# Two transformer blocks on one core: modulation pieces in packed column groups, branch gates computed ahead of the merge, and their places in the order of TensorE

### What is the reference?

```python
z = xn @ w_in                                  # q, k, v, o, gates, glu, latents, and gts (3 x 1024)
g = jax.nn.sigmoid(gts).reshape(B, S, 3, D)
merged = g[..., 0, :] * y_a + g[..., 1, :] * y_b + g[..., 2, :] * y_c
return merged @ w_out
```

```python
mod = silu(c) @ w_ada + b_ada                  # 1024 -> 6 x 1024
sh1, sc1, g1, sh2, sc2, g2 = jnp.split(mod, 6, axis=-1)
h = rms_norm(x, norm1_w) * (1.0 + sc1) + sh1
x = x + g1 * token_mixer(h, ...)               # gated delta rule and HGRN2
h = rms_norm(x, norm2_w) * (1.0 + sc2) + sh2
x = x + g2 * moe(h, ...)                       # 64 experts, 8 per token, and a shared one
```

### Which lines change?

1. **Modulation in four column groups.** `modulate()` now takes two pieces. The eight k-blocks go to four groups of 32 stationary columns, two after another in each, so the product holds four partial sums in four groups of 32 partitions. ACT copies it (`read_parts`), TensorE adds the groups and turns the result at once with a column `quarters` that is 1 at partitions 0, 32, 64 and 96 (`turn_modulation`, for two pairs), and ACT copies 8 columns (`read_modulation`). DVE's reads with `diagonal` are gone.
2. **All gate pieces before the merge.** They are plain fp32 (`feature_major`, or `half_of` for one half), `feature_major_by_parts` is gone. ACT copies each to `branch_gate(i, j)` and makes the sigmoids in place in three passes before the merge, plus those of g31 and g32 from the bank.
3. **Places.** The 8 pairs of the first mixer stand among the projections. g00 stands where TensorE waited for the latents; g01, g02, g10 after the convolution's sum; halves of g11 around the first scores; g12 to g22 in halves in attention; g30 to g32 in the memory. Attention scores run two heads ahead.
4. **Ring.** During the first mixer the stream uses 9 slots; slots 9 to 11 hold the branch gates. After it the 12 slots are used in the order `LATER`.
5. **Second mixer.** Two pairs before x is turned and their turning behind it, two pairs while the keys are normed and their turning before T0, none after the solve or `oA1`; the gate rows run before `o_ready` is waited for, and `mod_ready` is set earlier.

The core of the diff:

```diff
+N_MIX1, MIX1_SLOTS = 59, 9
+LATER = [(N_MIX1 - 9 + i) % 9 for i in range(5)] + [9, 10, 11] + [(N_MIX1 - 4 + i) % 9 for i in range(4)]
+def slot_of(n):
+    return n % MIX1_SLOTS if n < N_MIX1 else LATER[(n - N_MIX1) % SLOTS]
...
+        def branch_gate(i, j):
+            return ring[MIX1_SLOTS + i].ap()[:, 512 * j:512 * (j + 1)]
+        ada_parts = gmod[:, D:2 * D]
+        quarters = small[:, 248:249]
...
+            def half_of(name, b):
+                w = cols(piece(name) if b == 0 else ring[slot_of(order.index(name))].ap(), 0, KD, S)
+                ps = fill(name) if b == 0 else held(name)
+                for k in range(KD):
+                    last = pe.matmul(ps[:, b * S:(b + 1) * S], w[:, k, b * P:(b + 1) * P], xnT[:, k, :],
+                                     start=(k == 0), stop=(k == KD - 1))
+                if b:
+                    release(last, name)
...
+            def modulate():
+                q = modulated[0]
+                modulated[0] += 1
+                for b in range(2):
+                    w = cols(piece(f"ada{2 * q + b}"), 0, KD, S)
+                    if b == 0:
+                        ps = fill(f"ada_parts{q}")
+                    for kk in range(2):
+                        for j in range(4):
+                            k = 4 * kk + j
+                            last = pe.matmul(ps[32 * j:32 * (j + 1), b * S:(b + 1) * S],
+                                             cact[:, k:k + 1].to_broadcast([P, 32]), w[:, k, :],
+                                             start=(kk == 0), stop=(kk == 1))
+                    release(last, f"ada_parts{q}" if b else None)
+            def turn_modulation(n):
+                for q in (2 * n, 2 * n + 1):
+                    pe.wait_ge(*was_emptied(f"ada_parts{q}"))
+                ps = fill(f"mod{n}")
+                for c in range(8):
+                    last = pe.matmul(ps[:, c:c + 1], ada_parts[:, c * P:(c + 1) * P], quarters,
+                                     start=True, stop=True)
+                complete(last, f"mod{n}")
...
             for i in range(4):
                 token_major(f"vo{i}", 256)
+                if i % 2 == 0:
+                    modulate()
+                if i == 1:
+                    turn_modulation(2)
+            feature_major("g00")
+            modulate()
             pe.wait_ge(sem("latents_normed"), 1)
...
-            modulate(6)
+            feature_major("g01")
+            feature_major("g02")
+            feature_major("g10")
...
+            half_of("g11", 0)
+            pe.wait_ge(sem("headsT_ready"), 4)
+            score(0)
+            score(1)
+            half_of("g11", 1)
...
             for h in range(CH):
-                complete(last, f"sc{h}")
-                if h % 2:
-                    modulate(1)
-                if h:
-                    attend(h - 1)
+                turn_probs(h)
+                if h + 2 < CH:
+                    score(h + 2)
+                half_of(("g12", "g20", "g21", "g22")[h // 2], h % 2)
+                attend(h)
...
                 complete(last, f"kq{h}")
+                if h in (1, 2):
+                    half_of("g30", h - 1)
                 if h:
-                    modulate(1)
                     memory(h - 1)
-            modulate(1)
+            feature_major("g31")
             memory(AH - 1)
-            modulate(2)
+            feature_major("g32")
...
-            modulate(2)
-            turn_x("xV", 3)
+            modulate()
+            modulate()
+            turn_x("xV", 3, lambda: turn_modulation(4))
...
-            modulate(3)
+            modulate()
+            modulate()
             pe.wait_ge(sem("qk_unit"), 1)
...
+            turn_modulation(5)
             for half in range(2):
                 pe.wait_ge(sem("U_ready"), half + 1)
...
-            modulate(1)
             pe.wait_ge(sem("vb_ready"), 1)
...
-            modulate(2)
-            pe.wait_ge(sem("o_ready"), 1)
...
             pe.wait_ge(sem("mod_ready"), 1)
...
                 complete(last, f"gate_rows{g}")
+            pe.wait_ge(sem("o_ready"), 1)
+            for t in range(TT):
+                for half in range(2):
+                    turn(f"oo{t}{half}", [(o_t[:, t, (4 * half + i) * P:(4 * half + i + 1) * P], P)
...
+            def read_parts(q):
+                act.wait_ge(*full(f"ada_parts{q}"))
+                act.activation(ada_parts[:, 512 * (q % 2):512 * (q % 2 + 1)], held(f"ada_parts{q}"),
+                               ACT.Copy).then_inc(emptied(f"ada_parts{q}"), 1)
...
+            for n in range(N_MIX1):
+                if n >= MIX1_SLOTS:
+                    sp.wait_ge(piece_used, n + 1 - MIX1_SLOTS)
+                sp.dma_start(ring[slot_of(n)].ap(), stream_in[n]).then_inc(landed[slot_of(n)], 16)
+            for m in range(SLOTS):
+                if m < 5:
+                    sp.wait_ge(piece_used, N_MIX1 - 9 + m + 1)
+                elif m < 8:
+                    sp.wait_ge(sem("merged_ready"), 4)
+                else:
+                    sp.wait_ge(piece_used, N_MIX1 - 4 + (m - 8) + 1)
+                n = N_MIX1 + m
+                sp.dma_start(ring[slot_of(n)].ap(), stream_in[n]).then_inc(landed[slot_of(n)], 16)
```

More of the change, by code:

```diff
@@ L469, in project, with score, turn_probs @@
                     release(last, f"{name}11" if q == 3 else None)
-            def attend(h):
+            def score(h):
+                ps = fill(f"sc{h}")
+                for t in range(TT):
+                    last = pe.matmul(ps[:, t * S:(t + 1) * S], qkT[0:CQK, h, t * P:(t + 1) * P],
+                                     qkT[0:CQK, CH + h, :], start=True, stop=True)
+                complete(last, f"sc{h}")
+            def turn_probs(h):
                 pe.wait_ge(sem("probs_ready"), h + 1)
@@ L500, in _ @@
             modulated = [0]
-            def modulate(count):
-                for _ in range(count):
-                    name = f"ada{modulated[0]}"
-                    modulated[0] += 1
-                    w = cols(piece(name), 0, KD, S)
-                    ps = fill(name)
-                    for k in range(KD):
-                        last = pe.matmul(ps[:, 0:S], cact[:, k:k + 1].to_broadcast([P, P]), w[:, k, :],
-                                         start=(k == 0), stop=(k == KD - 1))
-                    release(last, name)
+            def modulate():
[20 more added lines that the diff above has]
+                complete(last, f"mod{n}")
             pe.wait_ge(inputs_landed, 48)
@@ L1210, in _ @@
             inverse_root(qkrs, qkss, CQK).then_inc(sem("head_rstd"), 1)
-            act.wait_ge(sem("conv_centred"), 1)
-            act.activation(usq, uc, ACT.Square).then_inc(sem("conv_squared"), 1)
-            act.wait_ge(*full("conv_var"))
-            steps.link(act.activation(usq[:, 0, :], held("conv_var")[:, 0:S], ACT.Ln, scale=1.0 / BW,
-                                      bias=C("eps")))
-            steps.link(act.activation(usq[:, 0, :], usq[:, 0, :], ACT.Exp, scale=-0.5))
-            act.nop().then_inc(emptied("conv_var"), 1)
-            act.nop().then_inc(sem("conv_rstd"), 1)
-            for g in range(4):
+            read_gate(1, 0)
+            read_gate(2, 0)
+            read_gate(0, 1)
+            for g in (0, 2, 1, 3):
                 for t in range(TT):
@@ new lines, in conv_affine, with score_max @@
+            def conv_affine():
+                dve.wait_ge(sem("conv_rstd"), 1)
+                steps.link(tt(uc, uc, usq[:, 0:1, :].to_broadcast([P, 4, S]), ALU.mult))
+                for j in range(4):
+                    steps.mark(ts(uc[:, j, :], uc[:, j, :], V("ln_g", j, j + 1), V("ln_b", j, j + 1),
+                                  ALU.mult, ALU.add))
+                steps.settle()
+                dve.nop().then_inc(sem("conv_affine"), 1)
+            def score_max(h):
+                dve.wait_ge(*full(f"sc{h}"))
+                steps.link(dve.tensor_reduce(smax[:, 2 * h:2 * h + 2], cols(held(f"sc{h}"), 0, TT, S),
+                                             AX.X, ALU.max))
+                ts(smax[:, 2 * h:2 * h + 2], smax[:, 2 * h:2 * h + 2], -CQK ** -0.5, None,
+                   ALU.mult).then_inc(sem("score_max"), 1)
@@ new lines, in _ @@
+            for h in range(2):
+                score_max(h)
+            for h in range(CH):
+                dve.wait_ge(sem("probs_summed"), h + 1)
+                steps.link(dve.reciprocal(ssum[:, 2 * h:2 * h + 2], ssum[:, 2 * h:2 * h + 2]))
+                steps.link(tt(prob[h % 2], prob[h % 2], spread(ssum[:, 2 * h:2 * h + 2], S), ALU.mult))
+                dve.nop().then_inc(sem("probs_ready"), 1)
+                if h + 2 < CH:
+                    score_max(h + 2)
+                if h == 1:
+                    conv_affine()
```

273 lines of the change are left out of this document (134 added, 139 removed).

### What does the profiler show before the change?

One profiled execution on the slowest core, in us unless ns is written; L12 is line 12 of the kernel. 1 busy time (PEld: TensorE's weight loads), 2 busy tenths in 40 slices (PEclk: granted clock), 3 DMA queues, 4 the chain that ended last, 5 costly groups with the idle time before them and its releaser, 6 DMA issues.

```text
span 2021.5 us, 24853 instructions
## 1 busy us (share of the span) xinstructions
PE 1844.8 (91%) x9050; PEld 955.7 (47%) x9050; DVE 517.8 (26%) x1153; ACT 302.2 (15%) x613; POOL 27.5 (1%) x37
## 2 busy tenths in 40 slices
PE   6988889978899999989999999998889999999996
PEld 5867579843222222222222248988554444444442
DVE  1826354221000000000000022754362222222222
ACT  1123222101000000000000022142222212221221
POOL 0000000000000000000000000002000000000000
PEclk9989899979999999999999999989989999999999
DMA  8444245526999999999999974310059999999995
GB/s 370 164 145 167 72 151 188 195 83 261 421 422 421 422 422 422 421 422 422 422 421 421 422 301 162 121 70 1 3 218 419 414 406 416 405 410 410 411 411 229
DMA packets 84178, 610.75 MB, mean 302 GB/s; under 512 B 9328, under 2 KB 9328, under 8 KB 10096
## 3 DMA queue, kind: packets, MB, share of 16 engines
q1 hardware_dynamic: 83936, 608.91, 74.4%
q10 hardware_dynamic: 144, 0.52, 0.1%
HBM read 702.72 MB, written 1.05 MB: 348 GB/s over the span
## 4 chain that ended last, share of the span: by engine, by line
PE 70%; DMA 19%; DVE 5%; ACT 3%; issue 2%; SPq 1%; DVEq 0%; ACTq 0%
PE bank L728 16%; DMA piece<-stream 16%; PE bank L1041 9%; PE bank L430 7%; PE bank L1052 5%; PE bank L420 4%; PE bank L1018 3%; DMA piece<-experts 3%; PE bank L464 3%; PE bank L511 3%; PE bank L443 3%; PE bank L1067 2%; PE bank L643 2%; PE bank L705 2%; PE bank L411 1%
## 5 line engine op out<-in xcount | busy, mean ns | idle before, releaser
L705 PE MATMUL bank<-piece,work 128*32 128x512 f32 x1536 | 311.5, 598 | 49.7 <-DMA piece<-stream 46.5
L728 PE MATMUL bank<-piece,work 128*32 128x512 f32 x768 | 332.2, 592 | 10.7 <-DMA piece<-stream 10.1
L1041 PE MATMUL bank<-piece,work 128*32 128x512 f32 (+1 forms) x1536 | 226.6, 594 | 0.9 <-issue 0.9
L728 PEld LDWEIGHTS bank<-piece,work 128*32 128x32 f32 x768 | 83.1, 110 | 258.9 <-issue 258.0
L705 PEld LDWEIGHTS bank<-piece,work 128*32 128x32 f32 x1536 | 72.6, 109 | 261.4 <-issue 133.0
L430 PE MATMUL bank<-xnT,piece 128*128 128x256 f32 x672 | 148.8, 383 | 0.0
L430 PEld LDWEIGHTS bank<-xnT,piece 128*128 128x128 f32 x672 | 128.7, 192 | 18.4 <-issue 0.8
L1041 PEld LDWEIGHTS bank<-piece,work 128*32 128x32 f32 (+1 forms) x1536 | 67.4, 119 | 142.4 <-issue 141.2
L1052 PE MATMUL bank<-piece,work 128*32 128x512 f32 (+1 forms) x768 | 123.5, 600 | 6.6 <-DVE work_r L2326 3.4
L1917 DVE COPY work<-bank 128x384 f32<-128x384 f32 x16 | 8.9, 558 | 367.7 <-PE bank L716 367.7
L1320 ACT ACTIVATE work<-bank 96x512 f32<-96x512 f32 x16 | 9.5, 593 | 588.8 <-PE bank L705 588.8
(11 more groups left out here) (380 smaller groups left out, 1667.8 us busy)
## 6 DMA issues: line engine op xcount, KB each, us to landing
piece<-stream SPq DMA_DIRECT2D x379, 1024.0 KB
piece<-experts SPq DMA_DIRECT2D x288, 1024.0 KB
cst<-const_pack SPq DMA_DIRECT2D x1, 1105.0 KB, 7.1
x_t<-x SPq DMA_DIRECT2D x1, 1024.0 KB, 4.9
result<-xn_t SPq DMA_DIRECT2D x2, 512.0 KB, 2.6
vec<-vec_pack SPq DMA_DIRECT2D x1, 598.5 KB, 8.1
gmod<-final_w ACTq DMA_DIRECT2D x1, 512.0 KB, 3.6
```

The source lines that it names most:

```text
L705: last = pe.matmul(bank[2 * m + i % 2][CAP * t:CAP * (t + 1), :], xe[i % 2][:, k, :], w[:, c, :], start=(k == 0), stop=(k == KD - 1))
L728: last = pe.matmul(bank[4 + half][CAP * j:CAP * (j + 1), :], hid1T[j % 2][:, f % 4, f // 4, :], w[:, ff, half * 512:(half + 1) * 512], sta ...
L1041: last = pe.matmul(H_BANK[width * i:width * (i + 1), :], xg2[g // 2 % 2][:, k, c:c + width], w[i][:, kk, :], start=(k == 0), stop=(k == KD ...
```

### How fast was the old version?

| | us |
|---|---|
| median of three runs | 2019.81 |
| the profiled execution | 2023.32 |
| its span in the trace | 2021.5 |
| PE busy | 1844.8 |
| DVE busy | 517.8 |
| ACT busy | 302.2 |
| first matmul of the first mixer's projections | 20.48 |
| output projection of the first mixer begins | 401.26 |
| first matmul of the first experts | 470.56 |
| last add of the first experts ends | 1183.73 |
| output projection of the second mixer begins | 1432.75 |

### What happened to the run time?

The kernel now needs 2.6% less time.

The changed kernel took **1967.93 us** (median of 4 runs, 1966.56 to 1969.05) against 2021.49 us (2017.22 to 2024.95) for the kernel before in the same comparison: ratio 0.9736, 95% interval 0.9714 to 0.9757. The forecast was 1959, range 1946 to 1980. The direction and the places are right; the time came out 9 us above the forecast. The gain is 53.6 us where 60.8 were forecast, and the kernel before measured 1.7 us more than in the forecast's 2019.81. The profiled execution is 1967.18 us, its span 1965.4.

A forecast was written before the change was run, and what follows sets the result against it. TensorE's chain bounds the mixers and weight transfers the expert stages. First mixer -54.8 and second -6.0 total -60.8 us, taken from the median of 2019.81: 1959, range 1946 to 1980.

The forecast's parts named there:

- Packed pairs: Modulation on TensorE: two pieces packed in four column groups take 1.75 us, against 6.9 before.
- estimated 3.1: Rival for packed pairs: weight loads show, a pair takes 3.1 us, eight add 10.8, time 1970; chance 0.10.
- Phase A: First mixer, projections to the turning of the latents: pairs, turnings and g00 added, +18.8 us.
- Phase B: First mixer, from there to the end of attention: eight gate pieces replace ten modulation pieces, no stall, +2.9 us.
- Phase C: First mixer, memory, paced by DVE: it loses modulation reads and a stall, -6.1 us, about 3 us of wait stay.
- Phase D: First mixer, merge: 119.2 us falls to 48.8 with the gates done earlier, cold start +2.5 included, -70.4 us.
- Seam: Between mixer and experts: the transfer-bound stage begins when the mixer ends, so each us off the mixer leaves the program.
- (a): Second mixer, norm: two pairs instead of two pieces ahead of turning x, -1.5 us, bounds -2.2 and +1.5.
- (c): Second mixer, solve's output: the single piece that delays it goes, -2.9 us.
- (d): Second mixer, output: gate rows and two DVE reads leave the chain, but the projection runs cold, net +0.9 us.
- (b): Second mixer, key products: DVE's three reads go, clock uncertain; all warm -5.2, all cold +4.5, taken -2.5 us.

The follow-up runs named there:

- group_by_group: The changed kernel with the two matmuls of each column group in a packed pair directly behind each other, not going round the groups: 1966.47 us, ratio 0.9732.
- attention_thin: The changed kernel with seven of the eight matmuls of each half gate piece in attention left out, which changes the values: 1979.89 us, ratio 0.9788.
- half_after: The changed kernel with the half gate piece of each attention step behind the head's product instead of ahead of it: 1970.72 us, ratio 0.9756.
- warm_fitted: The changed kernel plus filler matmuls of constants in TensorE's waits outside the expert stages, cut to the waits' length: 1952.78 us, ratio 0.9653.
- after_again: The changed kernel unaltered, run once more as a control: 1967.58 us, ratio 0.9741 against the kernel before.
- turning_late: The changed kernel with the last turning of the modulation moved from ahead of T0 to behind the solve: 1971.04 us, ratio 0.9746.

### Why was the prediction right, and where it was not?

*Packed pairs, 1.75 us.* Right: 1.73 in the steady state, 1.87 with the changes of shape. The Trainium skill ("TensorE: Matmul & The Clock Gate", Part 3, Packing small matmuls) lets a weight load overlap only where the row group differs, from which I had estimated 3.1. The trace does not agree, with 1.87 here and 1.97 for the other order in group_by_group. (The 0.17 us for four loads in that estimate stands in no row; three loads in 0.15 make 0.20 for four, and 3.3 a pair.)

*Phase A, +18.8.* Measured +21.4. The pairs gave 1.0 of the 2.6 missing (eight at 1.87). The projections, cut in pieces by pairs and turnings, took 1.5 more in all: 120.9 us from 27.56 to 148.49, less seven pairs and three turnings (18.1), is 102.8, against 101.3 before. The fourth turning fits into DVE's wait as forecast, 0.49 is left.

*Phase B, +2.9.* Measured +0.9: no stall in attention, as forecast. The eight heads took 45.8 for the forecast 46.8, and what stands ahead of them 34.4 for 35.5; both terms were summed from single rows, which overlap a little where they meet. attention_thin and half_after show both covers: some 1.9 us a step for the round trip of the scores, and some 0.3 a head for ACT's copy (2.7 / 8).

*Phase C, -6.1.* Measured -5.8, with 3.51 us of wait left (forecast 3).

*Phase D, -70.4.* Measured -70.5, with its parts: the wait open, the products 10.36 per three, the first with 0.61 of the clock (+2.3, forecast 2.5). DVE and the transfers pace none of it: from 301.65 to the last product TensorE has no wait.

*Seam.* Right in all runs: +40.7, +13.8 and some -5.5 us at the end of the first mixer all reached the end of the stage.

*(a) Norm, -1.5.* x is turned 1.4 earlier, as forecast. The lead at the wide projections grew by 2.2, since the narrow projection ahead of them took 7.0 us at full clock, where the kernel before had needed 8.7 at 0.80; that was not in the forecast, and half_after, with 21.1 us up to this point, lost it and more. *(c) Solve's output, -2.9.* The start came 2.9 earlier; its length is a matter of chance (4.8 or 6.3), for which the forecast had no term: 1.6 in the first profile. *(d) Output, +0.9.* From the end of the solve's output to the end of the projection the lead shrinks by 58.4 - 57.1 = 1.3: +1.3.

*(b) Key products, -2.5: the step that failed.* The lead grew by 0.7 in all: 0.4 up to the key products' start, 0.3 from there to the first solve round. This is no chance: in all six profiles without fillers and with packed pairs computed once, the key products ran slow, and from their start to the first round it was 11.4 to 11.6 us (11.7 before). DVE's three reads are gone, 2.7 us, as forecast. But the key products took 6.01 us at half clock instead of 3.57, and DVE waited 2.56 for them. What was to pay for that, T0 and the first round at full clock, did not: T0 was fast, yet the round began 1.90 behind it instead of 2.00, and the round itself was slow again, 3.41 us instead of 1.95, behind a wait of 0.74. It was slow (3.29 to 3.64) in eight of the ten other profiles, also where fillers kept the key products at full clock, and fast (2.35) in group_by_group and warm_fitted; why it is slow in some stays open. The bounds were -5.2 and +4.5, so the -0.7 is near their middle; I had taken -2.5, on the warm side, and gave no row for it.

The 9 us, then, have two parts. The profiled execution came out at 1967.2 against the 1962.5 forecast for it: 3.1 of that is the second mixer, 0.6 the first and some 1 the second expert stage. The 3.1 are 1.8 at (b), 1.6 at the solve's output and 0.4 at (d), less 0.7 at (a); in after_again, where (a) gave 3.1 and the solve's output cost nothing, the second mixer gave 6.0 in all, so that this sum is partly chance from one execution to the next. The other 4 us are medians: the profile that the forecast started from was 3.5 above its median, and the one after is 0.7 below its own.

### What carries over to other kernels?

Sum rows of the stage that holds the seam, and the large terms come out within 3 us; what moves the rest is the clock behind each wait that a removal leaves open, and it differs from one execution to the next. So compare several profiles of one kernel before a term of 2 us is read from a single one. When work is taken out of a wait, put something into it: matmuls of constants cut to the wait's length (counted in instructions, at the duration of the trace) gave 15 us here, and the same fillers twice as long cost 6, with overlapping intervals. A matmul with one useful row is worth packing into column groups before anything is moved about.

### What did the runs show of the hardware?

- Behind waits of 1.9 and 2.4 us the same program ran at half clock in some executions and at full clock in others (3.31 or 1.97; 6.33 or 4.81), and the first solve round did the same behind one of 0.74 us (3.41 at 0.56; 2.35 at 1.00 in group_by_group). Behind waits of 4.5 to 6.6 us in the second mixer it was slow in every profile. A wait of 2.99 was followed by matmuls at full speed in the one profile that had it.
- Whether matmuls of one column keep the clock up stays open: behind such a turning the solve's output took 4.80 in turning_late, but it also took 4.81 in after_again behind a plain wait. The router, 16 columns each, ran at half clock for 7.01 us in each profile but the two with fillers ahead of it (5.03 and 4.01).
- Four column groups at 256 columns run side by side, in either order: 1.93 and 1.97 us for what takes 7.07 unpacked.
